# Rotary multiplications of a transformer layer moved from GpSimd to VectorE

**Profile.** How to read it: one execution, slowest core, us unless ns; L and a number is a source line. 1 busy time by engine, 2 the same in 40 slices (tenths; PEclk the granted TensorE clock), 3 DMA queues, 4 the chain that set the end, 5 groups by cost and what they waited for, 6 DMA issues and landing times.

```text
span 2207.7 us, 29108 instructions
## 1 busy us (share of the span) xinstructions
PE 2189.7 (99%) x10471; PEld 1763.7 (80%) x10473; DVE 1191.6 (54%) x1536; ACT 977.1 (44%) x1549; POOL 1059.2 (48%) x525
## 2 busy tenths in 40 slices
PE   9999999999999999999999999999999999999999
PEld 7877778888888887778888888887787678888887
DVE  7877863222446877874222345858787745333301
ACT  5567633322214567744333214336645654444311
POOL 4963344444444883244444443433666653444442
PEclk9999999999999999999999999999999999999999
DMA  5332232333662332132333572321221012333332
GB/s 179 107 89 58 67 96 86 98 99 98 209 210 88 110 100 61 58 88 94 95 95 95 179 239 87 96 82 63 69 93 49 29 55 87 101 99 96 95 95 86
DMA packets 62870, 219.58 MB, mean 99 GB/s; under 512 B 7936, under 2 KB 8192, under 8 KB 62784
## 3 DMA queue, kind: packets, MB, share of 16 engines
q1 hardware_dynamic: 55296, 191.16, 29.0%
q10 hardware_dynamic: 7488, 27.27, 3.6%
HBM read 212.76 MB, written 2.10 MB: 97 GB/s over the span
## 4 chain that ended last, share of the span: by engine, by line
PE 92%; DVE 4%; ACT 2%; issue 1%; POOL 1%; DMA 0%; SPq 0%; ACTq 0%; POOLq 0%; DVEq 0%
PE bank L1691 28%; PE bank L1693 27%; PE bank L1692 27%; PE bank L1874 1%; PE bank L1946 1%; PE bank L1920 1%; PE bank L1765 1%; PE bank L2229 1%; ACT prob L650 1%; PE bank L2240 1%; POOL soft_lo L473 0%; DVE conv L1260 0%; PE bank L2273 0%; DVE conv L1262 0%; DMA raw<-stream 0%
## 5 line engine op out<-in xcount | busy, mean ns | idle before, releaser
L390 POOL TENSOR_TENSOR wl<-raw,wh 128x1024 fp32r<-128x1024 f32 x349 | 852.6, 2444 | 1029.9 <-ACT wh L529 1029.8
L1691 PE MATMUL bank<-hh,wh 128*128 128x512 f32 (+1 forms) x1984 | 775.2, 391 | 5.4 <-ACT root L866 2.1
L1693 PE MATMUL bank<-hh,wl 128*128 128x512 f32 (+1 forms) x1984 | 765.1, 386 | 0.0
L1692 PE MATMUL bank<-hl,wh 128*128 128x512 f32 (+1 forms) x1984 | 764.5, 385 | 0.0
L529 ACT ACTIVATE wh<-raw 128x1024 fp32r<-128x1024 f32 x351 | 369.7, 1054 | 586.5 <-PE bank L1693 543.9
L1691 PEld LDWEIGHTS bank<-hh,wh 128*128 128x128 f32 x1984 | 373.4, 188 | 90.4 <-issue 11.1
L1693 PEld LDWEIGHTS bank<-hh,wl 128*128 128x128 f32 x1984 | 373.4, 188 | 75.7
L1692 PEld LDWEIGHTS bank<-hl,wh 128*128 128x128 f32 x1984 | 373.7, 188 | 74.5 <-issue 1.7
L1691 PE MATMUL bank<-ah,wh 128*128 (+1 forms) x512 | 201.7, 394 | 0.0
L1693 PE MATMUL bank<-ah,wl 128*128 (+1 forms) x512 | 200.7, 392 | 0.0
L1692 PE MATMUL bank<-al,wh 128*128 (+1 forms) x512 | 198.7, 388 | 0.0
(11 more groups left out here) (374 smaller groups left out, 2786.0 us busy)
## 6 DMA issues: line engine op xcount, KB each, us to landing
raw<-stream SPq DMA_DIRECT2D x351, 512.0 KB, 3.6
ada_w<-ada ACTq DMA_DIRECT2D x48, 512.0 KB, 4.5
x<-x_t ACTq DMA_DIRECT2D x4, 512.0 KB, 7.7
out_t<-x SPq DMA_DIRECT2D x8, 256.0 KB, 2.1
th<-q SPq DMA_DIRECT2D x16, 64.0 KB
th<-q SPq DMA_DIRECT2D x64, 16.0 KB
q<-th SPq DMA_DIRECT2D x16, 64.0 KB, 2.0
cst<-consts SPq DMA_DIRECT2D x1, 640.0 KB, 5.7
```

Of the source, the lines that this page charges most:

```text
L390: nc.gpsimd.tensor_tensor(wl[:, slot, :], raw[:, raw_slot, :], wh[:, slot, :].bitcast(F32), ALU.subtract).then_inc(lo_ready, 1)
L1691: mm(dst, wh[:, slot, w], xh, start=start, stop=False)
L1692: mm(dst, wh[:, slot, w], xl, start=False, stop=False)
L1693: return mm(dst, wl[:, slot, w], xh, start=False, stop=stop)
```

**Old kernel.**

| what | value |
|---|---|
| time, median of 3 (lowest to highest) | 2209.36 us (2208.71 to 2209.6) |
| the profiled execution's own time / its span | 2209.6 us / 2207.7 us |
| PE busy | 2189.7 us, 99% |
| DVE busy | 1191.6 us, 54% |
| POOL busy | 1059.2 us, 48% |
| ACT busy | 977.1 us, 44% |
| mean granted TensorE clock | 0.998 |
| the chain that ended last, by engine | PE 92%, DVE 4%, ACT 2% |

**Task.**

```python
def first_block(x, ...):
    cos, sin = rope_tables(T)
    for l in range(DEPTH):                                   # DEPTH = 2
        proj = jnp.einsum('btd,de->bte', rmsnorm(x, norm_mix[l]), w_in[l])
        q, k, v, u, ug, ga, gb = jnp.split(proj, SPLITS, axis=-1)
        q = partial_rope(rmsnorm(q, q_norm[l]), cos, sin)    # 16 heads of 64, 16 of the 64 turned
        k = partial_rope(rmsnorm(k, k_norm[l]), cos, sin)    # 2 heads
        a_out = sliding_window_attention(q, k, v, sinks[l])
        c_out = conformer_conv(u, ug, ...)                   # depthwise conv of 31 taps, 512 channels, layernorm, silu, product
        merged = jax.nn.sigmoid(ga) * a_out + jax.nn.sigmoid(gb) * c_out
        x = x + jnp.einsum('btd,de->bte', merged, w_out[l])
        ...                                                  # gated feed-forward

def partial_rope(x, cos, sin):
    x1, x2, xp = x[..., :half], x[..., half:ROT_DIM], x[..., ROT_DIM:]
    return jnp.concatenate([x1 * c - x2 * s, x2 * c + x1 * s, xp], axis=-1)
```

**Patch.** The three instructions of each batch of turned rows leave GpSimd's program and stand in VectorE's. The first batch is turned after the taps that follow q tile 3, the second right after v is read, the third after `q_minus`. The two products of a batch follow each other, and one wait on VectorE's own semaphore stands ahead of the sum. Taps are dealt out anew: four fewer in the q loop, one fewer after v, four after the third batch, and the remaining three behind `gate(1)` instead of two ahead of it. The queue that issues the transfers sends the second and third batch home each one chunk earlier in its order.

```diff
--- before.py
+++ after.py
@@ -177,7 +177,7 @@
         hh_ready, hl_ready = stage("hh_ready"), stage("hl_ready")
         x_new = stage("x_new")
         lin_free = stage("lin_free")
-        k_wide, k_spread, rows_scaled, turned_rows = (stage(n) for n in ("k_wide", "k_spread", "rows_scaled", "turned_rows"))
+        k_wide, k_spread, turned_rows = (stage(n) for n in ("k_wide", "k_spread", "turned_rows"))
         rows_in, rows_back = [stage(f"rows_in{b}") for b in range(3)], [stage(f"rows_back{b}") for b in range(3)]
         half_tanh, glu_ready, vt_turned = (stage(n) for n in ("half_tanh", "glu_ready", "vt_turned"))
         scores_ready, max_ready, exp_ready, probs_ready = (stage(n) for n in ("scores_ready", "max_ready", "exp_ready", "probs_ready"))
@@ -241,7 +241,6 @@
         M_U, M_K, M_KSPREAD, M_V, M_VT, M_GU, M_LAYER = 0, 8, 12, 18, 19, 21, 65
         M_Q = [9, 10, 11, 13, 14, 15, 16, 17]
         R_AT, R_ROWS = 48, 32
-        TURN_AT = [C_Q + 4, C_GATE + 1, C_GATE + 3]
         R_TILES = [[KT, 0, 1, 2], [3, 4, 5, 6], [7]]
         R_BATCH = {t: (b, i) for b, tiles in enumerate(R_TILES) for i, t in enumerate(tiles)}
         EARLY_GATES, AHEAD = 2, 2
@@ -258,7 +257,7 @@
 
 
         SSD_EARLY, SSD_STEP = 14, 6
-        TAPS_U, TAPS_Q = [3, 4, 4, 4, 4, 5], [6, 6, 7, 8, 8, 7, 8, 8]
+        TAPS_U, TAPS_Q = [3, 4, 4, 4, 4, 5], [6, 6, 7, 8, 8, 5, 7, 7]
         N_ADDS = TAPS - 1
         PRODUCTS_AT = {i: 2 for i in range(4, C_V)} | {C_V: 3, C_GATE: 2}
         ADDS_AT = {4: 1} | {i: 2 for i in range(5, C_V)} | {C_V: 3, C_GATE: 2}
@@ -370,11 +369,11 @@
                         take_rows(l, KT)
                     if t == 5:
                         rows_home(l, 0)
-                refills(c0 + C_V + ahead, c0 + C_GATE + 2 + ahead)
+                refill(c0 + C_V + ahead)
                 rows_home(l, 1)
-                refills(c0 + C_GATE + 2 + ahead, c0 + C_GATE + 4 + ahead)
+                refill(c0 + C_GATE + ahead)
                 rows_home(l, 2)
-                done = c0 + C_GATE + 4 + ahead
+                done = c0 + C_GATE + 1 + ahead
             refills(done, N_CHUNKS)
             for t in range(KT):
                 sp.wait_ge(x_new, XN + 8 + t + 1)
@@ -403,17 +402,6 @@
                 if j > 1:
                     pool.wait_ge(tap_added, N_ADDS * l + j - 1)
                 nc.gpsimd.tensor_tensor(conv[:, 1, :], conv[:, 1, :], th[:, 0, 4 + (j - 1) % 4, :], ALU.add).then_inc(tap_added, 1)
-
-            def turn_rows(l, b):
-                n = R_ROWS * len(R_TILES[b])
-                own_rows, others = rows[b % 2][0:n, :], other_rows[b % 2][0:n, :]
-                pool.wait_ge(rows_in[b], 16 * 5 * len(R_TILES[b]) * (l + 1))
-                if l == 0 and b == 0:
-                    pool.wait_ge(tables_in, 16)
-                nc.gpsimd.tensor_tensor(own_rows, own_rows, cos[0:n, :], ALU.mult).then_inc(rows_scaled, 1)
-                nc.gpsimd.tensor_tensor(others, others, sin[0:n, :], ALU.mult).then_inc(rows_scaled, 1)
-                pool.wait_ge(rows_scaled, 2 * (3 * l + b + 1))
-                nc.gpsimd.tensor_tensor(own_rows, own_rows, others, ALU.add).then_inc(turned_rows, 1)
 
             done = 2
             pool.wait_ge(lo_ready, 2)
@@ -428,8 +416,6 @@
                     for j in range(added, added + adds):
                         add_tap(l, j)
                     added += adds
-                    if i in TURN_AT:
-                        turn_rows(l, TURN_AT.index(i))
                 done = c0 + C_GATE + 16 + RW
             q0 = CB + B_Q
 
@@ -1124,6 +1110,14 @@
                 dve.wait_ge(glu_ready, CT * l + CT)
                 taps(5)
 
+                def turn_rows(b):
+                    n = R_ROWS * len(R_TILES[b])
+                    own_rows, others = rows[b % 2][0:n, :], other_rows[b % 2][0:n, :]
+                    dve.wait_ge(rows_in[b], 16 * 5 * len(R_TILES[b]) * (l + 1))
+                    tt(own_rows, own_rows, cos[0:n, :], ALU.mult)
+                    link(tt(others, others, sin[0:n, :], ALU.mult))
+                    tt(own_rows, own_rows, others, ALU.add).then_inc(turned_rows, 1)
+
                 for t in range(KT):
                     if t == 1:
                         invert(k_rstd[:, :], k_root[:, :])
@@ -1133,10 +1127,13 @@
                         dve.wait_ge(lin_free, m0 + M_KSPREAD)
                         stt(k[:, :], k[:, :], par_l(l, "qk_gain", 0), bank[:, M_KSPREAD % 4, :], ALU.mult, ALU.mult).then_inc(lin_free, 1)
                     taps(TAPS_Q[t])
+                    if t == 3:
+                        turn_rows(0)
                 dve.wait_ge(used, c0 + C_V + 1)
                 dve.wait_ge(lin_free, m0 + M_V)
                 tt(v_t[:, :], bank[:, M_V % 4, :], rstd[:, :], ALU.mult).then_inc(lin_free, 1)
-                taps(4)
+                turn_rows(1)
+                taps(3)
                 def gate(g, b):
                     dve.wait_ge(used, c0 + C_GATE + g + 1)
                     if g >= 2:
@@ -1148,8 +1145,10 @@
                 nc.vector.tensor_copy(v[:, :, :], bank[:, M_VT % 4, :].rearrange("p (a b) -> p a b", a=BLK)).then_inc(lin_free, 2)
                 invert(q_scale[:, :], q_root[:, :])
                 ts(q_minus[:, :], q_scale[:, :], -1.0, None, ALU.mult)
+                turn_rows(2)
+                taps(4)
+                gate(1, M_V % 4)
                 taps(len(own) - tapped[0])
-                gate(1, M_V % 4)
 
                 def maxima(g):
                     n, j = group(g)
```

**Effect.** New time over old: 1.0089, so slower.

The kernel after takes 2228.59 us (median of 5 runs, 2227.02 to 2230.34) against 2209.36 us before: 19.2 us slower, a ratio of 1.0089, 95% interval [1.0076, 1.0102]. The profiled execution spans 2226.6 us. First the page's part 1 and the engine line of part 4 (the chain that ended last), which answer to the earlier trace rows.

A forecast was written before the change was run, and what follows sets the result against it. The prediction took TensorE as the bound, with nothing gained by relieving GpSimd. A stop of 0.9 us in each of two layers, 1.8 us, added to 2209.4 us gave 2211.2 us, range 2208.4 to 2214.5 us.

The forecast's parts named there:

- The place and kind of the loss: Ahead of scores(1): TensorE, busy for 99% of the span, stands still about 0.9 us a layer for gate(1)'s bank.
- The price of an instruction: Turning on VectorE: an element-wise 128x512 float32 instruction in SBUF takes 0.68 us, a batch of three about 2.0 us.
- The sum that followed: After q_minus (126.0), third batch 2.0 and four taps 3.1 put gate(1) at 131.1 to 131.8; stop 0.9 us, twice.
- The strongest way to the other side: Third batch and taps overlap more, gate(1) ends before 130.9, no stop at scores(1), a later weight wait shrinks: 2208.5 us.
- The order of the taps: Behind gate(1): three taps put the first maxima about 4 us later, but two gate tiles of TensorE cover that.

**Why the prediction was wrong.**

The prediction was 2211.2 us, in the range 2208.4 to 2214.5 us, with a chance of 0.20 for slower by over 0.2%. Measured were 2228.59 us, ratio 1.0089 [1.0076, 1.0102].

**The main cause.** VectorE's turning instructions read two operands in SBUF, and those that started while a GpSimd instruction ran, eight of the nine of the first layer, ended only 0.54 to 0.55 us after that instruction did. Three batches of them took 15.1 us a layer instead of 6.0, gate(1), the read of the bank that TensorE's second group of scores, scores(1), needs, came 6.65 us later than forecast (137.75 instead of 131.1 us), and TensorE stood still for 7.6 us in each of two layers. With the second operand taken from a PSUM bank, and nothing else changed, all 18 turning instructions of the two layers took 0.67 to 0.69 us and the kernel 2210.61 us. With both operands in SBUF but GpSimd's instructions of this stretch cut to 64 columns they took 0.67 to 0.81 us and the kernel 2210.94 us. The Trainium skill's page "SBUF — State Buffer", in "Who interferes with whom", says that a VectorE instruction with two SBUF inputs contends with a GpSimd instruction that reads SBUF, and that one with at most one SBUF input, outside the two-port modes, does not. The traces agree on both: 2.83 us beside a GpSimd instruction of 2.40 us with two such inputs, 0.67 us beside one of 2.41 us with one.

**The place and kind of the loss: right.** The prediction held that TensorE is the bound, that taking work off GpSimd gives nothing back, and that the loss would be a stop of TensorE ahead of scores(1), where it waits for gate(1). That wait is the one large new one, 15.3 us in the two layers.

**The price of an instruction: wrong, and this is the step that failed.** A batch was put at 3 x 0.68 = 2.0 us, by an addition of VectorE at 162.42 us in the trace before; the batches took 5.86, 4.13 and 5.11 us. That addition too reads two operands in SBUF, but GpSimd's last instruction ahead of it had ended at 161.87, so it ran beside an idle GpSimd. The turning runs in the q, v and gate stretch, where GpSimd is busy with weight rests of 2.4 us and tap additions of 1.3 us. The price there could have been read from the same trace. These are small operations of VectorE on 128x4 elements before the change, the last of them less than 3 us ahead of the row that gave the price, and GpSimd's instructions beside them (start us, us, instruction):

```profile
133.84 0.82 DVE L1162 TENSOR_TENSOR row_max<-row_max,q_minus 128x4 f32<-128x4 f32 x1
134.69 1.22 DVE L1163 TENSOR_TENSOR neg_max<-row_max,neg_sink 128x4 f32<-128x4 f32 x1
135.94 1.21 DVE L1165 TENSOR_TENSOR sink_arg<-par,neg_max 128x4 f32<-128x4 f32 x1
...
159.53 2.37 DVE L1165 TENSOR_TENSOR sink_arg<-par,neg_max 128x4 f32<-128x4 f32 x1
```

```profile
132.25 2.39 POOL L390 TENSOR_TENSOR wl<-raw,wh 128x1024 fp32r<-128x1024 f32 x1 [0.77 <-ACT wh L529]
134.60 1.29 POOL L413 TENSOR_TENSOR th<-th,cst 128x512 f32<-128x512 f32 x1
135.85 1.29 POOL L414 TENSOR_TENSOR th<-th,cst 128x512 f32<-128x512 f32 x1
...
159.47 2.40 POOL L390 TENSOR_TENSOR wl<-raw,wh 128x1024 fp32r<-128x1024 f32 x1 [5.08 <-ACT wh L529]
```

The same operations took 0.16 us from 131.70 on, with GpSimd idle. Here each ends within 0.03 us of the end of a GpSimd instruction (134.66 and 134.64; 135.91 and 135.89; 137.15 and 137.14; 161.90 and 161.87): they show the wait and not the work.

**The sum that followed: right for the price it used.** The forecast stop of 0.9 us a layer and 2211.2 us are what the kernel does where GpSimd does not hold VectorE up: 0.8 us and 2210.61 us with an operand from PSUM, 1.0 us and 2210.94 us with GpSimd's instructions cut short. With the measured batches in place of 2.0 us the same sum gives the measured stop: v is read at 120.66 us (117.30 with an operand from PSUM), the second batch ends so late that gate(0) follows it without idle time and q_minus starts at 129.46 instead of 125.82 us, and the third batch (5.1 us) and four taps (3.1 us) bring the start of gate(1) to 137.75.

**The clock: left out.** The prediction gave a stop its own length and nothing for the clock. For a stop as short as the forecast one that was right: with stops of 0.8 and 1.0 us the granted clock stayed at 1.00. Before the change the granted clock was 1.00 around scores(1); in the stop of 7.6 us it fell to 0.50, the 1.2 GHz level, and the products after it ran at that level, which cost 2.2 us more a layer. With TensorE kept at products during the wait the clock stayed at 1.00 and the time was 2223.93 us instead of 2228.59.

**The strongest way to the other side: did not happen.** It held that VectorE's work overlaps more, so that gate(1) ends before 130.9 us, and that a later wait of TensorE for a weight rest shrinks with less work on GpSimd. gate(1) ended at 138.44 us. No wait of TensorE for a weight rest stands in the list of its waits in either kernel, so there was nothing to shrink.

**The order of the taps: no cost.** With the taps and gate(1) in the new order but the turning left on GpSimd the kernel took 2208.8 us, ratio 1.0002 [0.9992, 1.0012].

**What to carry to other kernels.**

Price an instruction that moves to VectorE by rows from the stretch into which it moves, and look at what GpSimd runs there: with two operands in SBUF it took the rest of the running GpSimd instruction and 0.55 us more, up to 2.83 us instead of 0.68. Short operations that suddenly take as long as GpSimd's, and end when those end, are the sign. Where the work has to be on VectorE beside a busy GpSimd, an operand in PSUM (0.67 to 0.69 us) or short GpSimd instructions (0.67 to 0.81 us) kept it near its own price. Both were shown by runs that left work out: one did not bring the right operand into PSUM, the other did part of GpSimd's work only, so what either costs in a whole kernel is open. A stop of TensorE as long as this one, 7.6 us, is priced with the products at half clock that follow it.

**What the runs showed of the hardware that was not expected.**

- GpSimd is held up as well: a tap addition of 1.27 to 1.29 us took 1.53 to 1.75 us beside VectorE's turning instructions. Where both engines had work queued, their instructions ended in turns: in the second batch GpSimd's additions ended at 121.46, 123.16 and 124.85 us, and VectorE's instructions at 122.01, 123.70 and 125.40 us. VectorE's products and sums that ran beside such additions took 1.64 to 1.77 us.
- A stop of TensorE of 0.8 to 1.0 us ahead of scores(1) left the granted clock at 1.00 in the stretch that holds it; one of 7.6 us took it to 0.50.
